# Three blocks instead of two kept out of the scatter in a mixture-of-experts tail, with the pair add moved to GpSimd

### What is the reference?

```python
def _moe(h, P, l):
    ...
    e_prob, e_idx = lax.top_k(jax.nn.softmax(el_sel, axis=-1), MOE_TOP_K)
    ...
    for g in range(MOE_GROUPS):
        a = jnp.einsum('td,edf->tef', x, P['w_e_gate'][l, g])
        b = jnp.einsum('td,edf->tef', x, P['w_e_up'][l, g])
        hid = jax.nn.silu(a) * b * combine[:, g, :, None]
        y = y + jnp.einsum('tef,efd->td', hid, P['w_e_down'][l, g])
    return y.reshape(B, L, D)

x = x + g2[:, None] * _moe(h2, P, l)
y_prompt = _rmsnorm(xp, norm_final)    # and the same for y_sample
```

### What does the change do?

`KEPT` goes from 2 to 3: 29 blocks are scattered, and three are added through one-hot products. With it the block whose down product is taken ahead of the next block's work (`LAST_SENT`) is block 28, not 29. GpSimd scatters each block as soon as its result is written; before, a scatter was issued two blocks behind the gathers. SyncE issues the pair loads ahead of the load of `norm_final`. GpSimd adds the two pair rows of each tile; VectorE adds the residual to that sum, and then TensorE's product. TensorE no longer brings in the first pair row by a product with the identity. The branch for further blocks (`n > 0`) is adapted.

```diff
-KEPT = 2
+KEPT = 3
 LAST_SENT = NBLK - KEPT - 1
...
-            sp.wait_ge(gu_full, END[max(pos for pos in range(EXPERTS) if pos % SETS == 4)] + 1)
-            sp.dma_start(fin_n, I["norm_final"].partition_broadcast(P)).then_inc(nfin_in, 16)
             sp.wait_ge(dn_full, NBLK - KEPT)
             sp.wait_ge(scatters_done, 1)
             for t in range(NT):
                 load_pairs(t)
+            sp.wait_ge(gu_full, END[max(pos for pos in range(EXPERTS) if pos % SETS == 4)] + 1)
+            sp.dma_start(fin_n, I["norm_final"].partition_broadcast(P)).then_inc(nfin_in, 16)
...
             pool.wait_ge(pairs_cleared, 16)
-            BEHIND = 2
-            for n in range(NBLK - KEPT + BEHIND):
+            for n in range(NBLK - KEPT):
                 if n + BUFS < NBLK:
                     pool.wait_ge(xT_full, n + 1)
                     gather(n % BUFS, tokens_of(n + BUFS))
-                if n >= BEHIND:
-                    pool.wait_ge(dn_free, n - BEHIND + 1)
-                    scatter((n - BEHIND) % BUFS, rows_of(n - BEHIND))
+                pool.wait_ge(dn_free, n + 1)
+                scatter(n % BUFS, rows_of(n))
             for u in range(BUFS):
                 pool.wait_ge(y_sent[u], 16 * SENT[u])
             pool.sem_inc(scatters_done, 1)
+
+            def add_pairs(loaded_rows):
+                for t in range(NT):
+                    pool.wait_ge(fin_in[t], loaded_rows)
+                    pool.tensor_tensor(fin_d[t][:, 0, :], fin_d[t][:, 0, :], fin_d[t][:, 1, :], ALU.add
+                                       ).then_inc(pairs_added, 1)
+
+            add_pairs(32)
...
-                elif n in range(NBLK - 3, NBLK - 3 + KEPT):
-                    if n == NBLK - 3:
+                elif n >= NBLK - KEPT:
+                    if n == NBLK - KEPT:
                         dve.wait_ge(gu_full, END[max(pos for pos in range(EXPERTS) if pos % SETS == 3)] + 1)
-                    one_hots(n - NBLK + 3)
+                    one_hots(n - NBLK + KEPT)
...
-            def add_second(t):
-                dve.wait_ge(fin_in[t], 32)
-                tt(x1[:, t, :], x1[:, t, :], fin_d[t][:, 1, :], ALU.add).then_inc(fin_sum, 1)
-
-            add_second(0)
+            dve.wait_ge(nfin_in, 16)
+            def add_residual(t):
+                dve.wait_ge(pairs_added, t + 1)
+                tt(fin_d[t][:, 0, :], fin_d[t][:, 0, :], x1[:, t, :], ALU.add).then_inc(fin_sum, 1)
+
+            add_residual(0)
             for n in range(NT + 1):
                 if n + 1 < NT:
-                    add_second(n + 1)
+                    add_residual(n + 1)
                 if n < NT:
                     dve.wait_ge(fin_sum, n + 1)
                     dve.wait_ge(tail_full, n + 1)
-                    tt(x1[:, n, :], pair_ps[n % 4][:, :], x1[:, n, :], ALU.add).then_inc(fin_sq, 1)
+                    tt(x1[:, n, :], pair_ps[n % 4][:, :], fin_d[n][:, 0, :], ALU.add).then_inc(fin_sq, 1)
                 if n:
                     t = n - 1
-                    if t == 0:
-                        dve.wait_ge(nfin_in, 16)
                     dve.wait_ge(fin_rms, t + 1)
...
             freed = [(xT_free, NBLK), (gu_free, NBLK), (ht_free, NBLK), (dn_free, NBLK), (fin_sq, 1)]
-            halves = [[pair_ps[t % 4][:, HD2 * h:HD2 * (h + 1)] for h in range(2)] for t in range(NT)]
-
-            def first_rows(t):
+            for t in range(NT):
                 pe.wait_ge(*freed[t])
-                pe.wait_ge(fin_in[t], 32)
-                for h in range(2):
-                    mm(halves[t][h], ident, fin_d[t][:, 0, HD2 * h:HD2 * (h + 1)], start=True, stop=False)
-
-            pe.wait_ge(hot_ready, KEPT)
-            first_rows(0)
-            first_rows(1)
-            pe.wait_ge(dn_free, NBLK)
-            for t in range(NT):
-                if t >= 2:
-                    first_rows(t)
+                halves = [pair_ps[t % 4][:, HD2 * h:HD2 * (h + 1)] for h in range(2)]
                 for i in range(KEPT):
+                    pe.wait_ge(hot_ready, i + 1)
+                    pe.wait_ge(dn_free, NBLK - KEPT + i + 1)
                     for h in range(2):
                         rows = slice(CAP * h, CAP * (h + 1))
-                        ins = mm(halves[t][h], hot[i][t][rows], yg[(NBLK - KEPT + i) % BUFS][rows, :], start=False,
+                        ins = mm(halves[h], hot[i][t][rows], yg[(NBLK - KEPT + i) % BUFS][rows, :], start=(i == 0),
                                  stop=(i == KEPT - 1))
                 ins.then_inc(tail_full, 1)
```

More of the change, by code:

```diff
@@ L738, in build @@
         wout_read = sem("output_weights_read")
-        gates_kept = sem("gate_rows_kept")
+        gates_kept, pairs_added = sem("gate_rows_kept"), sem("pair_rows_added")
         lead_chosen, lead_ready = sem("early_experts_chosen"), sem("early_expert_ids_ready")
@@ L865, in _ @@
                 sp.wait_ge(scatters_done, 2)
+                sp.wait_ge(pairs_added, NT)
                 for t in range(NT):
@@ L1102, in _ @@
                 pool.sem_inc(scatters_done, 1)
+                add_pairs(32 + 32)
         @block.scalar
@@ L2106, in _ @@
                         dve.memset(hot[i][t], 0.0).then_inc(hot_ready, 1)
-                for t in range(NT):
-                    dve.wait_ge(fin_in[t], 32 + 32)
-            def add_second(t):
-                dve.wait_ge(fin_in[t], 32)
-                tt(x1[:, t, :], x1[:, t, :], fin_d[t][:, 1, :], ALU.add).then_inc(fin_sum, 1)
-            add_second(0)
+                dve.wait_ge(pairs_added, 2 * NT)
+            dve.wait_ge(nfin_in, 16)
[3 more added lines that the diff above has]
+            add_residual(0)
             for n in range(NT + 1):
                 if n + 1 < NT:
-                    add_second(n + 1)
+                    add_residual(n + 1)
                 if n < NT:
```

### Where does the old version spend its time?

One profiled execution on the slowest core, in us unless ns is written; L12 is line 12 of the kernel. 1 busy time (PEld: TensorE's weight loads), 2 busy tenths in 40 slices (PEclk: granted clock), 3 DMA queues, 4 the chain that ended last, 5 costly groups with the idle time before them and its releaser, 6 DMA issues.

```text
span 1062.0 us, 13977 instructions
## 1 busy us (share of the span) xinstructions
PE 996.5 (94%) x5099; PEld 602.7 (57%) x5099; DVE 568.7 (54%) x1318; ACT 229.2 (22%) x453; POOL 206.5 (19%) x270
## 2 busy tenths in 40 slices
PE   4999999999999999999999999999989999995866
PEld 2567776877655555665666666555556555552432
DVE  4477748143688677776768434146554323231227
ACT  4120001100355454444421100021111111110103
POOL 2340000010493001011121421112121333331100
PEclk9999999999999999999999999999999999997989
DMA  9951211150543343232222751571899999999994
GB/s 321 290 163 58 79 41 40 58 159 22 177 136 103 115 149 120 80 120 80 80 80 79 241 164 40 191 165 40 331 383 361 415 414 414 413 412 415 415 400 180
DMA packets 94052, 210.89 MB, mean 199 GB/s; under 512 B 7790, under 2 KB 63660, under 8 KB 85664
## 3 DMA queue, kind: packets, MB, share of 16 engines
q1 hardware_dynamic: 81952, 184.96, 48.2%
q0 software_dynamic: 11792, 24.93, 7.0%
q10 hardware_dynamic: 240, 0.11, 0.1%
HBM read 201.16 MB, written 20.40 MB: 209 GB/s over the span
## 4 chain that ended last, share of the span: by engine, by line
PE 77%; DVE 10%; DMA 5%; SPq 4%; issue 3%; ACT 1%; DVEq 0%; ACTq 0%; POOLq 0%
PE pair L2145 24%; PE pair L2138 10%; PE pair L2521 8%; PE pair L2190 7%; PE pair L2538 4%; PE pair L2141 4%; PE pair L2326 3%; PE pair L2137 3%; PE pair L2410 3%; DVE hyena_region L1718 2%; DVE ring_region L1718 2%; DMA mixer_region<-in_w_e_down 2%; SPq L803 1%; SPq L775 1%; PE pair L2550 1%
## 5 line engine op out<-in xcount | busy, mean ns | idle before, releaser
L2138 PE MATMUL pair<-hT_region,ring_region 128*128 128x512 f32 x192 | 98.3, 594 | 0.0
L1016 POOL TENSOR_TENSOR dft_region<-dft_region,padded_region 128x640 f32<-128x640 f32 x24 | 38.4, 1601 | 299.9 <-DVE padded_region L1640 299.9
L2145 PE MATMUL pair<-hT_region,ring_region 128*128 128x320 f32 x336 | 96.5, 441 | 0.1
L2145 PEld LDWEIGHTS pair<-hT_region,ring_region 128*128 128x128 f32 x336 | 63.8, 193 | 30.0 <-issue 5.3
L2019 DVE TENSOR_TENSOR mixer_region<-pair,mixer_region 128x128 f32<-128x128 f32 x32 | 9.3, 291 | 122.2 <-ACT mixer_region L1302 120.3
L2190 PE MATMUL pair<-ring_region,dft_region 128*128 128x512 f32 x160 | 71.4, 596 | 2.4 <-issue 2.3
L2137 PEld LDWEIGHTS pair<-hT_region,ring_region 128*128 128x128 f32 x192 | 35.4, 190 | 46.3 <-issue 42.7
L1718 DVE SCALAR_TENSOR_TENSOR ring_region<-ring_region,scT 128x256 f32<-128x256 f32 x112 | 56.5, 504 | 0.0
L1718 DVE SCALAR_TENSOR_TENSOR hyena_region<-ring_region,scT,hyena_region 128x256 f32<-128x256 f32 x112 | 55.9, 499 | 0.0
L1032 POOL DMA_INDIRECT mixer_region<-h_rows,token_rows x32 | 32.8, 1024 | 113.4 <-PE pair L2141 93.6
L1302 ACT ACTIVATE mixer_region<-pair 128x128 f32<-128x128 f32 x32 | 8.9, 277 | 195.4 <-PE pair L2521 139.3
(11 more groups left out here) (501 smaller groups left out, 1917.4 us busy)
## 6 DMA issues: line engine op xcount, KB each, us to landing
ring_region<-in_w_ada SPq DMA_DIRECT2D x24, 1024.0 KB, 7.9
ring_region<-in_w_gate SPq DMA_DIRECT2D x16, 1024.0 KB, 5.6
ring_region<-in_w_in SPq DMA_DIRECT2D x13, 1024.0 KB, 5.5
ring_region<-in_w_e_gate SPq DMA_DIRECT2D x11, 1024.0 KB, 17.5
ring_region<-in_w_e_up SPq DMA_DIRECT2D x11, 1024.0 KB, 20.5
ring_region<-in_w_e_down SPq DMA_DIRECT2D x20, 512.0 KB, 20.0
hyena_region<-in_w_e_gate SPq DMA_DIRECT2D x10, 1024.0 KB, 18.3
hyena_region<-in_w_e_up SPq DMA_DIRECT2D x10, 1024.0 KB, 24.0
```

Source lines behind the costliest of these rows:

```text
L1016: pool.tensor_tensor(merged[:, dj, :], merged[:, dj, :], gtmp, ALU.add).then_inc(merged_add, 1)
L2138: return mm(ps_[0:m, W0 + TC:1024], lhsT, rhs[:, TC:T], start=start, stop=stop)
L2145: ins = mm(out, weights[:, kt, :], columns[:, kt, :], start=(kt == 0), stop=(kt == KD // 2 - 1))
```

### What were the times without the change?

| | before |
|---|---|
| median of 3 runs (lowest to highest) | 1064.75 us (1063.65 to 1066.01) |
| the profiled execution's own time | 1063.65 us |
| its span | 1062.0 us |
| TensorE matmul busy | 996.5 us (94%) |
| VectorE busy | 568.7 us (54%) |
| ScalarE busy | 229.2 us (22%) |
| GpSimd busy | 206.5 us (19%) |
| mean DMA rate over the span | 199 GB/s |
| mean granted TensorE clock | 0.986 |

### What was predicted before the run?

The end was bound first by the DMA stream, then VectorE. An earlier first sum (1.9 us) and the last tile's wait (0.3), against some 0.2 us, gave 2.0 us off 1064.75: 1062.7 us, range 1060.8 to 1064.9.

### Faster or slower?

The edit cost 0.73% of the run time.

| | before | after |
|---|---|---|
| median (lowest to highest) | 1064.55 us (1063.65 to 1066.01, 4 runs) | 1072.24 us (1068.61 to 1074.93, 4 runs) |
| ratio to before | | 1.0073 [1.0052, 1.0094] |
| profiled execution's own time / span | 1063.65 / 1062.0 us | 1074.54 / 1072.9 us |
| issue of the last weight load | 1009.98 | 1015.00 |
| last block's result starts | 1034.70 | 1048.55 |

The profiled execution of the changed kernel came 5.0 us later to its last weight load. That moment moves from execution to execution: in the nine traces of the experiments it lies from 0.9 us ahead of the kernel before to 5.4 us behind it, and 4.2 us behind it in a kernel whose edit touches only the tail. Counted so, the tail is 5.9 us longer.

A forecast was written before the change was run, and what follows sets the result against it.

The forecast's parts named there:

- The pair loads are issued right behind the weights but land only 1.8 us earlier: Tail loads: issued about 1015.8, not 1024.35; 1.2 us earlier for norm_final, 0.6 us for the scatter left out.
- The part put down to `norm_final`'s place, 1.2 us: DMA queue in the tail: pair rows land 1.2 us earlier because norm_final is loaded behind them.
- 415 GB/s without a gap until 1039: DMA engines before the change: taken to run at about 415 GB/s without a gap until about 1039.
- TensorE is no limit any more, at 3.0 us a tile: TensorE in the tail: loses the identity product, gains a third kept block, needs 3.0 us a tile.
- GpSimd adds a tile in 2.34 us, the first two tiles until 1038.0: First add moved to GpSimd: 2.34 us a tile, tile 0 until 1035.6, tile 1 until 1038.0.
- VectorE's first residual adds end at 1039.3 and its first sum starts at 1039.6: VectorE in the tail: first sum at about 1039.6 where it was 1041.5, a gain of 1.9 us.
- VectorE's own work stays: VectorE in the tail: its own work was claimed to stay the same.
- Down products and one-hots behind the last blocks cost 0.2 us: Behind the last blocks: moved down products and one-hots cost some 0.2 us against the gain.
- The strongest way to the other side: Tail: five GpSimd adds slowed by VectorE to 4.4 us each, until 1055.1; total 1066.6 us; chance of slower 0.11.

### Why was the prediction wrong?

The forecast was 1062.7 us, 2.0 us faster; the kernel took 1072.24 us against 1064.55, 7.7 us slower (ratio 1.0073, 1.0052 to 1.0094).

**The main cause** is that VectorE's first residual add, and the first sum behind it, were held from two sides at once, each of which nearly suffices alone: the first sum came 37.8 us after the last weight load and not 31.5. Which of the two weighs more the runs don't tell.

One side is VectorE's wait for `norm_final`. The change moved that load behind the ten pair loads, and moved VectorE's wait for it from the first normalisation, which reads it, to a place ahead of the first residual add, which doesn't. In the profiled execution the load was issued at 1034.27 us and landed 15.0 us later, at about 1049.3; the residual adds began at 1049.75 and the first sum at 1052.85. Put alone into the kernel before, this load order and wait gave 1070.08 us, a ratio of 1.0041 (1.0025 to 1.0057), about 4.4 us; the first sum came at 37.2 us after the last weight load. In the changed kernel with the third block's one-hots made a block earlier, moving only this wait back to the first normalisation brought the first sum from 37.7 to 32.4 us and the ratio from 1.0064 (1.0042 to 1.0085) to 1.0020 (1.0007 to 1.0032).

The other side is the pair add on GpSimd, which slowed VectorE beside it: first the one-hots and scaling factors of the last blocks, which held the last result until 1049.30, then the residual adds. With `norm_final` loaded in front in the changed kernel, so that this side stood alone, the first sum still came at 36.4 us; the ratio was 1.0032 (1.0018 to 1.0046). The pair add put alone into the kernel before, where the one-hots are done before it starts, gave 1070.43 us, a ratio of 1.0044 (1.0027 to 1.0061), about 4.7 us; the first sum came at 34.0 us.

Because the two lie side by side, taking out only the slow one-hots (1.0064) gained nothing that can be told from noise, and the two don't add up: put alone into the kernel before they lengthen the tail in the traces by 5.3 and 3.2 us, together with all else in the change by 5.9 us. (By the times it is 4.4 and 4.7 against 7.7 us, with intervals too wide to tell this from a plain sum.)

Point by point:

- *The pair loads are issued right behind the weights but land only 1.8 us earlier, as the DMA engines are busy anyway.* Right. Counted from the last weight load, GpSimd got the first tile after 23.1 us in the changed kernel (1038.13 less 1015.00); TensorE had started on it after 25.0 us in the kernel before (1034.97 less 1009.98). That is 1.9 us. The part put down to `norm_final`'s place, 1.2 us, came out too: 23.2 us with the load last and 24.5 us with it in front, in two kernels that are otherwise alike in their loads. (The forecast read the DMA rate before as 415 GB/s without a gap until 1039; the row dips to 326 to 373 GB/s between about 1022 and 1027. It did no harm to this step.)
- *TensorE is no limit any more, at 3.0 us a tile.* Right: 52 of its 60 instructions are in the trace and took 12.97 us, which is 3.0 us for the 12 of a tile, and no sum of VectorE waited for TensorE.
- *GpSimd adds a tile in 2.34 us, the first two tiles until 1038.0.* Right for the changed kernel: 2.34 us each for the first four, and two tiles done 28.0 us after the last weight load, as forecast. There VectorE had no residual add to run beside them. With `norm_final` loaded in front and the third block's one-hots made a block earlier, GpSimd needed 11.49 us for four adds, 2.87 us each, and VectorE's second residual add 3.36 us, not 1.23.
- *VectorE's first residual adds end at 1039.3 and its first sum starts at 1039.6.* This is the step that failed. It followed the landing of the pair rows and GpSimd's adds, but not the wait for `norm_final` that the diff puts ahead of the first residual add. The prediction counted the new place of the load only as a gain of 1.2 us. The first sum came 37.8 us after the last weight load, at 1047.8 on the clock of the trace before: 8.2 us later than forecast. The rows for this were at hand: with the first tile landing at 1033.1 and 2.5 us for each tile of 1 MB, as forecast, the fifth lands at 1043.1 and the 512 KB of `norm_final` behind it at about 1044.4, an estimate; measured, it landed 34.3 us after the last weight load, at 1044.3 on that clock.
- *VectorE's own work stays.* Right: from the first sum to the end of the span 20.5 us before, 20.1 us after.
- *Down products and one-hots behind the last blocks cost 0.2 us.* This term failed too, and would have sunk the forecast by itself: the last result came 8.9 us later, 33.5 us after the last weight load and not 24.7. Five one-hots took 6.91 us beside GpSimd's adds and the scaling factors behind them 2.80 us (1.06 and 0.74 alone). With GpSimd's adds held until the last result was written they took 1.06 and 0.75 us again, so GpSimd was the cause. This delay ends with the wait for `norm_final`, and so either hides the other. The forecast put VectorE's one-hots and factors and GpSimd's adds into the same microseconds and gave their meeting no price on VectorE's side.
- *The strongest way to the other side: GpSimd's adds slowed by VectorE, 1066.6 us.* Half right: the two do slow each other, and GpSimd's adds beside residual adds took up to 3.4 us, not the 4.4 of that forecast. But the end came by the other direction, VectorE slowed by GpSimd, which it did not name, and by the wait for `norm_final`.

GpSimd and VectorE took turns, one whole instruction at a time. In the run with `norm_final` loaded in front and the one-hots made a block earlier, GpSimd started an add at 1041.83 (2.35 us); VectorE's add started at 1041.90 and ended 3.36 us later, which is the rest of GpSimd's add and then its own 1.1 us; GpSimd's next add, from 1044.14, ended after 3.34 us. In the changed kernel a short one-hot (0.28 us alone) could wait for a whole add of 2.34 us: the longest took 2.42 us. The Trainium skill ("SBUF — State Buffer", section "SBUF: two separate sides") describes a port pair shared by VectorE and GpSimd, which is locked for whole instructions and blocks the other side fully, where VectorE's operation has two SBUF inputs or runs in a two-port mode. The traces here agree for the residual adds and the scaling factors, which read two operands from SBUF; in which mode the one-hots ran no row shows. They also show which operations were spared: VectorE's sums that read one operand from PSUM took 1.21 us beside GpSimd's adds as elsewhere.

The order of gathers and scatters (each block's scatter now stands right behind its result, and the next gather behind that) was no main cause. With the scatters back behind the gathers, the changed kernel took 1072.22 us, no less, though TensorE no longer waited for gathered rows; moved up alone in the kernel before, they gave a ratio of 1.0014 (0.9997 to 1.0031), which leaves room for up to 3.3 us. TensorE's waits of up to 7.2 us in all were in the main made up before the tail. What the third kept block is worth by itself was not measured. With the wait for `norm_final` at the first normalisation and the one-hots a block earlier the ratio was still 1.0020 (1.0007 to 1.0032); GpSimd's adds are in that kernel still, and how much of the rest they make was not measured. In the traces the changed kernel's tail is 5.9 us longer, against 7.7 us by the medians; the 1.8 us between them is within what one execution differs from another on the way to the tail, and stays open. So does why the median fell by 4.0 us with `norm_final` loaded in front while the tail in the trace became only 1.0 us shorter.

### What carries over to other kernels?

Follow every wait that a diff moves, not only the work: a wait belongs directly ahead of the instruction that reads the data, and a load moved to the end of a full queue lands behind all that is queued (here 34.3 us after the last weight load, where it had been 22.3). When waits are parallel, the profile's small last wait (0.45 us here) hides a delay of many microseconds; ask when the thing waited for would have been there, and remove suspects in pairs. Before moving an add to GpSimd to relieve VectorE, look at what VectorE does in those same microseconds: here both worked from SBUF and took turns, and moving five adds made the kernel slower (ratio 1.0044).

### What did the hardware show that was not expected?

- Short VectorE operations from SBUF passed only between GpSimd's adds of 128x1024 float32 (2.34 us each): of five one-hots of 0.28 us beside three such adds three took 1.90, 2.42 and 2.36 us, each until an add had ended, and the other two passed in between. Together they needed 6.91 us, 5.85 us more than alone, while the adds stayed at 2.34 us.
- Issuing transfers earlier into a full queue mostly moved the waiting: the pair loads were issued 8.4 us earlier, counted from the last weight load, but the eight issues of pair rows took SyncE 11.06 us instead of 4.26, and the median landing went from 10.2 to 14.6 us, for a first tile 1.9 us earlier. The Trainium skill ("DMA: Bandwidth & Descriptors", section "Queues, rings and completion order") says that an engine's descriptors are consumed in the order of the ring; the trace agrees in that `norm_final`, issued last at 1034.27, was the last to land.
- TensorE's waits for gathered rows in the middle of the expert stage (up to 7.2 us in all) left the end nearly where it was: in the kernel before with the scatters moved up, the weight loads lay up to 3.7 us further behind those of the kernel before near 890 us than at 845 us, and were back to within 1 us of that by the last weight load. Why they caught up no run tests.
